# Moving three of eight probability transposes of the first mixers from TensorE to VectorE and DRAM, with GpSimd's normalisation and a new order of the queues

### Which function is being tuned?

```python
h = rmsnorm(x, g_pre_mix[l])
z = einsum('bsd,de->bse', h, w_in[l])      # queries, keys, values of four attentions
o_moba = moba_attention(qa, ka, va)        # with 256 rows: causal softmax attention
o_fox  = blocked_causal_attention(qb, kb, vb, HEAD_DIM ** -0.5, cum)
o_mla  = blocked_causal_attention(q_full, k_full, v_c, ...)   # keys and values from a latent
o_dil  = dilated_mixture(qd, kd, vd)       # three strided windows, mixed by their sums
y = einsum('bse,ed->bsd', concatenate([o_moba, o_fox, o_mla, o_dil]), w_out[l])
x = x + rmsnorm(y, g_post_mix[l])
```

### What does the change do?

It touches only the first mixers of the two layers (and, in the feed-forward parts, the counts that `blocked`, `stored` and `fetched` are compared with). The probabilities of M1, D0 and D1 are no longer transposed by TensorE. VectorE only forms the reciprocals of their sums; GpSimd multiplies (`weigh` on POOL); VectorE transposes 32x32 squares (`turn_probs`, 1024 elements per partition for M1 and D1, 512 for D0); SP stores them to a new DRAM tensor `held_p[t]` (512 KB for tile 1, 256 KB for tile 0) and fetches them back in four quarters. The products with the values read what was fetched. The copies `p_out` of the three items are gone.

All queues get a new order. TensorE forms the values of M1 only after `values_chunk(0, FV)`, those of D0 after `chunk(1, FQ0, 0)`, those of D1 after `values_chunk(1, FV)`. ScalarE takes over `k_turned` of M1 and D0 from VectorE. On SP the steps behind units 11 to 14 become, in this order: unit 12: store and fetch M1, store L0, store D0; unit 13: fetch L0, fetch D0; unit 14: store L1, fetch L1, store D1, fetch D1.

```diff
+            def store_p(l, n):
+                t = ITEM[n][1]
+                i = sent_p(l, n)
+                sp.wait_ge(blocked[t], i + 1)
+                if i:
+                    sp.wait_ge(fetched[t], 16 * i)
+                sp.dma_start(held_p[t], p_blocks[t]).then_inc(stored[t], 16)
+            def fetch_p(l, n):
+                t = ITEM[n][1]
+                i = sent_p(l, n)
+                sp.wait_ge(stored[t], 16 * (i + 1))
+                sp.dma_start(p_blocks[t].rearrange("p (q n) -> p q n", q=4),
+                             held_p[t].rearrange("(q c) (b n) -> (c b) q n", q=4, b=4)).then_inc(fetched[t], 16)
...
-                    if u == 11:
+                    if u == 12:
+                        store_p(l, M1)
+                        fetch_p(l, M1)
                         store_qk(l, L0)
-                    elif u == 12:
+                        store_p(l, D0)
+                    elif u == 13:
                         fetch_qk(l, L0)
-                    elif u == 13:
+                        fetch_p(l, D0)
+                    elif u == 14:
                         store_qk(l, L1)
-                    elif u == 14:
                         fetch_qk(l, L1)
+                        store_p(l, D1)
+                        fetch_p(l, D1)
...
+            def weigh(n, l):
+                t = ITEM[n][1]
+                pool.wait_ge(recd, 8 * l + n + 1)
+                pool.tensor_tensor(probs[t], probs[t], rec(n).unsqueeze(2).broadcast_to([P, H, P * (t + 1)]), ALU.mult
+                                   ).then_inc(p_norm, 1)
...
                 latent_query_rope(0, l)
+                weigh(M1, l)
+                weigh(D0, l)
                 latent_query_rope(1, l)
+                weigh(D1, l)
...
+            def turn_probs(n, l):
...
+                dve.wait_ge(p_norm, 8 * l + n + 1)
...
+                flat = probs[t].rearrange("p h s -> p (h s)")
+                V.transpose(p_blocks[t].rearrange("p (b k c) -> p b k c", b=4, c=32),
+                            flat.rearrange("p (k c b) -> p b k c", c=32, b=4)).then_inc(blocked[t], 1)
```

VectorE's queue in the mixer, the part that changes (the removed lines and the new ones):

```diff
                 maxima(M1, l)
-                k_turned(D0, l)
                 refill(b + 4)
                 mask(D0, l)
-                weigh(M1, l)
                 maxima(D0, l)
-                lo(b + 5 + W, 0)
-                p_out(M1, l)
+                inverse(M1, l)
+                refill(b + 5)
+                turn_probs(M1, l)
+                rotate_dil(1, l)
+                turn_qk(L0, l)
                 dil_weights(D0, l)
                 dil_sums(D0, l)
-                weigh(D0, l)
-                lo(b + 5 + W, 1)
-                heads_lo(M1, l)
-                rotate_dil(1, l)
-                heads_lo(D0, l)
-                turn_qk(L0, l)
+                inverse(D0, l)
                 lo(b + 6 + W, 0)
                 lo(b + 6 + W, 1)
+                turn_probs(D0, l)
+                refill(b + 7)
                 mask(D1, l)
                 maxima(D1, l)
-                lo(b + 7 + W, 0)
-                lo(b + 7 + W, 1)
+                turn_qk(L1, l)
                 dil_weights(D1, l)
                 dil_sums(D1, l)
-                weigh(D1, l)
-                turn_qk(L1, l)
+                inverse(D1, l)
+                heads_lo(M1, l)
                 mask(L0, l)
                 maxima(L0, l)
-                p_out(D1, l)
                 lo(b + 8 + W, 0)
+                dve.wait_ge(p_norm, 8 * l + D1 + 1)
                 weigh(L0, l)
                 lo(b + 8 + W, 1)
-                heads_lo(D1, l)
+                turn_probs(D1, l)
+                heads_lo(D0, l)
```

TensorE's queue:

```diff
                 values_chunk(0, DV, 5)
-
-                turn_p(M1)
                 chunk(1, DQ0, 1, 3)
...
-                values(M1)
-
-                chunk(0, FQ0, 0, 6, lambda: turn_p(D0))
...
-                values(D0)
+                chunk(0, FQ0, 0, 6)
                 pe.wait_ge(rope_d[1], 3 * l + 3)
+                pe.wait_ge(masked, 8 * l + D0 + 1)
                 turn_qk(D1)
                 ups(1)
...
                 chunk(0, FQ0, 1, 6)
                 values_chunk(1, DV, 5)
                 values_chunk(0, FV, 7)
...
+                values(M1)
                 scores(L0)
-                turn_p(D1)
...
                 turn_qk(F0)
                 chunk(1, FQ0, 0, 6)
...
+                values(D0)
+                pe.wait_ge(masked, 8 * l + D1 + 1)
+                scores(F0)
+                chunk(1, FQ0, 1, 6)
+
+                turn_p(L0)
...
+                out_part(0, OUT_M, M0, True, False)
...
+                values(L0)
+                scores(L1)
+                out_part(0, OUT_D, D0, False, False)
+
+                values_chunk(1, FV, 7)
...
                 values(D1)
...
                 turn_p(F0)
...
+                out_part(0, OUT_L, L0, False, False)
                 values(F0)
```

More of the change, by code:

```diff
@@ L166, with moved_p, moved_rank, sent_p @@
 ITEM = [("moba", 0), ("moba", 1), ("dil", 0), ("dil", 1), ("mla", 0), ("fox", 0), ("mla", 1), ("fox", 1)]
-T1_ORDER = {M1: 0, D1: 1, L1: 2, F1: 3}
-T0_ORDER = {M0: 0, D0: 1, L0: 2, F0: 3}
 QK_ORDER = {M0: 0, M1: 1, D0: 2, D1: 3, F0: 4, F1: 5}
+VAL = {M0: 0, M1: 1, D0: 2, L0: 3, D1: 4, F0: 5, L1: 6, F1: 7}
 PIECES1 = [("q", L0), ("k", L0), ("q", L1), ("k", L1)]
-def build(nc, A, held, held_piece, held_qk, held_x, out):
+MOVED_P = (M1, D0, D1)
+def moved_p(n):
+    return sum(1 for m in MOVED_P if ITEM[m][1] == ITEM[n][1])
+def moved_rank(n):
+    return sum(1 for m in MOVED_P if m < n and ITEM[m][1] == ITEM[n][1])
+def sent_p(l, n):
+    return (NJ + moved_p(n)) * l + moved_rank(n)
+def sent_f(F, t):
+    return NJ * F + sum(1 for m in MOVED_P if ITEM[m][1] == t) * min(F + 1, LAYERS)
+def stayed(n, tiles=(0, 1)):
+    return sum(1 for m in range(n) if m not in MOVED_P and ITEM[m][1] in tiles)
+STAYED, STAYED1 = stayed(8), stayed(8, (1,))
+def build(nc, A, held, held_piece, held_qk, held_x, held_p, out):
     with ExitStack() as ctx:
@@ L529, in value_bank, with p_moved @@
         def value_bank(n):
-            return T(1, 256) if n in (L1, F1) else D(1, 1, 256)
+            return T(1, 256) if n in (D1, L1, F1) else D(1, 1, 256)
         def turned_before(n):
-            return sum(1 + ITEM[m][1] for m in range(n))
+            return sum(1 + ITEM[m][1] for m in range(n) if m not in MOVED_P)
+        TURNS_P = turned_before(8)
+        p_blocks = [trail[:, 768:1280], inner[:, 0:4, :].rearrange("p a n -> p (a n)")]
+        def p_moved(n, e, h):
+            t = ITEM[n][1]
+            if t == 0:
+                return p_blocks[0].rearrange("p (q h s) -> p h q s", q=4, h=H)[:, h]
+            return p_blocks[1].rearrange("p (q h e s) -> p h e q s", q=4, h=H, e=2)[:, h, e]
         block = ctx.enter_context(nc.Block())
@@ L547, in store @@
             def store(t, F, j):
[L548 removed]
+                n = sent_f(F, t) + j
                 sp.wait_ge(blocked[t], n + 1)
[L550 to L551 removed]
+                sp.wait_ge(fetched[t], 16 * n)
                 sp.dma_start(held[t], blocks(t)).then_inc(stored[t], 16)
             def fetch(t, F, j):
[L556 removed]
+                sp.wait_ge(stored[t], 16 * (sent_f(F, t) + j + 1))
                 if NJ * F + j:
@@ L1815, in mask @@
                 earlier = [i for i in range(n) if ITEM[i][1] == t]
-                if earlier:
-                    dve.wait_ge(p_turned, 12 * l + turned_before(earlier[-1] + 1))
+                if earlier and earlier[-1] in MOVED_P:
+                    dve.wait_ge(blocked[t], sent_p(l, n))
+                elif earlier:
+                    dve.wait_ge(p_turned, TURNS_P * l + turned_before(earlier[-1] + 1))
                 if n in (M0, D0):
@@ L2804 @@
     held_qk = [nc.dram_tensor(f"held_qk{i}", (P, 384), F32, kind="Internal").ap() for i in range(2)]
+    held_p = [nc.dram_tensor(f"held_p{t}", (P, 512 * (1 + t)), F32, kind="Internal").ap() for t in range(2)]
     held_x = [nc.dram_tensor(f"held_x{t}", (P, 512), F32, kind="Internal").ap() for t in range(2)]
-    build(nc, args, held, held_piece, held_qk, held_x, out)
+    build(nc, args, held, held_piece, held_qk, held_x, held_p, out)
     r = run_bass_kernel_spmd(nc, [arrays], core_ids=[0])
```

112 lines of the change are left out of this document (57 added, 55 removed).

### Where does the old version spend its time?

How to read it: one execution, slowest core, us unless ns; L and a number is a source line. 1 busy time by engine, 2 the same in 40 slices (tenths; PEclk the granted TensorE clock), 3 DMA queues, 4 the chain that set the end, 5 groups by cost and what they waited for, 6 DMA issues and landing times.

```text
span 1738.6 us, 22208 instructions
## 1 busy us (share of the span) xinstructions
PE 1728.0 (99%) x8141; PEld 1434.5 (83%) x8141; DVE 1222.5 (70%) x1583; ACT 928.7 (53%) x1438; POOL 102.6 (6%) x257
## 2 busy tenths in 40 slices
PE   8999999999999999999999999999999999999998
PEld 7888888888888888888888888888888888888887
DVE  8977656888666766567976766676656797676665
ACT  6665445666544554455564554455445556455443
POOL 5110000201000000001000100000000100010000
PEclk9999999999999999999999999999999999999999
DMA  8548776665877678868775677777786777658773
GB/s 268 154 148 252 232 227 209 187 182 161 244 231 224 211 239 253 251 207 265 229 256 194 199 239 231 224 223 236 244 253 219 256 225 261 202 187 240 234 222 122
DMA packets 343516, 384.45 MB, mean 221 GB/s; under 512 B 90128, under 2 KB 273968, under 8 KB 343152
## 3 DMA queue, kind: packets, MB, share of 16 engines
q1 hardware_dynamic: 340928, 375.29, 69.0%
q0 software_dynamic: 2176, 7.75, 1.5%
q10 hardware_dynamic: 304, 0.01, 0.0%
HBM read 353.62 MB, written 29.36 MB: 220 GB/s over the span
## 4 chain that ended last, share of the span: by engine, by line
PE 95%; DVE 2%; ACT 1%; DMA 1%; POOL 1%; issue 0%; DVEq 0%; POOLq 0%; ACTq 0%
PE Dp L2263 29%; PE Gp L2263 19%; PE Tp L2263 19%; PE Dp L2231 8%; PE Dp L2232 8%; PE Dp L2233 8%; PE Dp L2283 1%; PE Gp L2471 1%; ACT Z L1218 1%; DVE wlo L1472 0%; PE Tp L2246 0%; DMA bfor<-in_b_forget 0%; PE Gp L2480 0%; DVE Z L1863 0%; PE Dp L2493 0%; DMA posi<-in_positions 0%
## 5 line engine op out<-in xcount | busy, mean ns | idle before, releaser
L1472 DVE TENSOR_TENSOR wlo<-raw,whi 128x1024 fp32r<-128x1024 f32 (+1 forms) x608 | 712.6, 1208 | 278.1 <-ACT whi L969 277.9
L969 ACT ACTIVATE whi<-raw 128x1024 fp32r<-128x1024 f32 (+1 forms) x608 | 607.6, 1045 | 377.3 <-PE Dp L2263 123.3
L2263 PE MATMUL Dp<-whi,a_hi 128*128 128x512 f32 (+1 forms) x668 | 179.7, 391 | 0.5 <-DVE a_lo L1544 0.4
L2263 PE MATMUL Dp<-whi,a_lo 128*128 128x512 f32 (+1 forms) x668 | 178.5, 388 | 0.0
L2263 PE MATMUL Dp<-wlo,a_hi 128*128 128x512 f32 (+1 forms) x668 | 177.2, 387 | 0.0
L2263 PEld LDWEIGHTS Dp<-wlo,a_hi 128*128 128x128 f32 x668 | 124.8, 188 | 25.6 <-DVE wlo L1472 0.4
L2263 PEld LDWEIGHTS Dp<-whi,a_lo 128*128 128x128 f32 x668 | 124.4, 188 | 24.9
L2263 PEld LDWEIGHTS Dp<-whi,a_hi 128*128 128x128 f32 x668 | 122.8, 188 | 26.4 <-issue 1.3
L2231 PE MATMUL Dp<-whi,b_hi 128*128 128x512 f32 (+1 forms) x364 | 144.5, 397 | 0.0
L2233 PE MATMUL Dp<-whi,b_lo 128*128 128x512 f32 (+1 forms) x364 | 141.5, 389 | 0.0
L2232 PE MATMUL Dp<-wlo,b_hi 128*128 128x512 f32 (+1 forms) x364 | 141.4, 389 | 0.0
(11 more groups left out here) (287 smaller groups left out, 2219.5 us busy)
## 6 DMA issues: line engine op xcount, KB each, us to landing
raw<-in_ffn_w_gate_up SPq DMA_DIRECT2D x176, 512.0 KB, 5.0
raw<-in_w_in SPq DMA_DIRECT2D x132, 512.0 KB, 4.9
raw<-in_ffn_w_down SPq DMA_DIRECT2D x88, 512.0 KB, 4.4
raw<-in_w_gate SPq DMA_DIRECT2D x44, 512.0 KB, 4.0
raw<-in_w_up SPq DMA_DIRECT2D x44, 512.0 KB, 5.1
raw<-in_w_down SPq DMA_DIRECT2D x44, 512.0 KB, 4.5
held<-Z SPq DMA_DIRECT2D x132, 128.0 KB, 4.4
Z<-held SPq DMA_DIRECT2D x132, 128.0 KB, 4.7
```

Of the source, the lines that this page charges most:

```text
L969: return nc.scalar.activation(whi[g % W][0:rows, c0:c0 + n], raw[g % R][0:rows, c0:c0 + n], ACT.Copy).then_inc(hi_done, 1)
L1472: return V.tensor_tensor(wlo[g % W][0:rows, c0:c0 + n], raw[g % R][0:rows, c0:c0 + n], whi[g % W][0:rows, c0:c0 + n].bitcast(F32), ALU.sub ...
L2263: return mm(bank, a[:, 4 * h + k, tile(t)], w[g % W][:, n * k:n * k + n], start=start, stop=stop, skip_group_check=True)
```

### How long did it take before?

| | |
|---|---|
| time, median of 3 runs | 1740.05 us (1739.87 to 1740.68) |
| span of the profiled execution, first to last instruction | 1738.6 us |
| TensorE busy | 1728.0 us, 99% |
| VectorE busy | 1222.5 us, 70% |
| ScalarE busy | 928.7 us, 53% |
| GpSimd busy | 102.6 us, 6% |
| granted TensorE clock | 1.000 of full speed |
| DMA queue of SyncE | 375.29 MB, 69.0% of 16 engines' span |

### What was expected?

TensorE, 99% busy, bounds the kernel; stalls of 2.1 + 0.5 + 1.2 less 2.1 saved and 0.1 for switches give +1.5 us per layer, +3.0 on 1740.05: 1743.1 us. Own range 1741 to 1745.5, with rivals 1735.5 to 1747.

### What happened to the run time?

Change in run time: +0.15%.

| | before | changed |
|---|---|---|
| median of 13 executions each, same chip | 1740.23 us (1739.67 to 1742.65) | 1742.44 us (1741.46 to 1748.1) |
| span of the profiled execution | 1738.6 us | 1740.6 us |
| TensorE busy | 1728.0 us | 1723.5 us |
| VectorE busy | 1222.5 us | 1227.9 us |
| GpSimd busy | 102.6 us | 118.7 us |

The ratio is 1.0015, with a 95% interval from 1.0008 to 1.0022: 2.2 us slower by the medians, 2.0 by the spans, where +3.0 had been forecast. The interval lies above 1, so the slowdown is real, but it is smaller than the 0.2% that the prediction had set as its bound. The slowest of the thirteen executions, 1748.1 us, is also the one with the lowest mean granted clock, 0.997 against 0.998 to 1.000 in the others.

The account below looks back on a forecast made before the run.

Parts of the forecast that it names:

- The sign: Whole kernel: slower, +3.0 us on the profiled span, 1738.6 to 1741.6 us.
- the mechanism: First mixers: GpSimd and VectorE exclude each other and SP's queue delays operands, so TensorE stalls; chance 0.40.
- the two places: TensorE idle before turning D1's queries and keys, 2.1 us, and before L0's scores, 1.2 us, per layer.
- Step 1: TensorE's wait for `rope_d[1]`: GpSimd's M1 multiplication holds VectorE 2.3 us, rotation ends at 64.6; stall 2.1 us per layer.
- Step 2: TensorE's wait for the split for `chunk(0, FQ0, 1)`, late on VectorE: stall 0.5 us per layer (0 to 1).
- step 3: TensorE's wait for L0's queries and keys, fetched behind D0's store: landing 79.4, stall 1.2 us per layer (0 to 4.9).
- What TensorE loses: Turning probabilities of M1, D1 (0.79 us each) and D0 (0.40), plus a 0.16 us wait: 2.14 us per layer.
- What was called covered: DRAM round trips of M1, D0 and D1 arrive before use, L1's exponentials about in time: costed at 0.
- The sum: Per layer 2.1 + 0.5 + 1.2 - 2.1, less about 0.1 for fewer product switches: +1.5 us.
- Rival A: Engines work side by side, GpSimd's long instruction not holding VectorE: 1737.0 us, or 1735.8 without remainders; chance 0.27.
- Rival B: DMAs behind D0's store land later than 4.1 us, 0.8 to 3.7 us more per layer: 1744.7 to 1750.5; chance 0.20.
- Rival C: VectorE's delays fall where TensorE has weights ready; only the rotation wait remains: 1740 us; chance 0.13.

Follow-up runs that it names:

- the last kernel above: Kernel before with only D1 moved, VectorE dividing, and D1's transposing put behind L0's masking, division and two splits: 1737.92 us, ratio 0.9989.
- the early-fetch kernel: Changed kernel with SyncE's fetch of L0 moved ahead of the store of D0: 1741.52 us, ratio 1.0011.
- both orders: Changed kernel with VectorE's rotation of D1 ahead of M1's transposing and the fetch of L0 ahead of D0's store: 1745.94 us, ratio 1.0034.
- both together: Changed kernel with GpSimd's M1 multiplication cut to 64 elements and the fetch of L0 ahead of D0's store: 1738.35 us, ratio 0.9991.

### Why was the prediction right?

The sign, the mechanism and the two places were right: 1742.4 measured, 1743.1 forecast, inside the narrow range of 1741 to 1745.5. That the time came within a microsecond owes something to luck: steps 1 and 2 were priced 0.7 us per layer too high, which step 3, 0.4 too low, hides in part, and the saving was 0.3 larger than forecast.

- **What TensorE loses.** Forecast 2.14 us per layer, 0.16 of it idle, and about 0.1 for fewer switches of kind; measured 2.10 us of busy time in layer 0 though 0.2 us of waiting hide in it, so 2.3. The part that the earlier trace rows had too small is D1's turning: it was priced like M1's, while the last kernel above shows that without it, and without the 0.16 us beside it, 1.25 us fell away, not 0.95. The prediction's "nothing" for reading the fetched operand in runs of 32 held: M1's products took 1.09 us, 1.10 before.
- **Step 1.** Forecast a stall of 2.1 us, measured 1.66 in either layer. The mechanism is shown (the hold of 1.47 us comes and goes with GpSimd's instruction). The term that was mis-sized is the hold: GpSimd's 1024 elements took 1.90, not the 2.3 us extrapolated from 64 elements, and VectorE stood for 1.47 of them, not for all, as GpSimd had begun 0.28 us earlier while VectorE waited for ScalarE. So the rotation ended at 63.67, not 64.6; TensorE came at 62.06, not 62.5, which gives half of that back; these 0.4 us are the 0.38 by which the profiled execution was early at 49 us.
- **Step 2.** Forecast 0.5 us, measured some 0.2, hidden in one row. D0's 512 elements held the pair of splits by 0.86 us (3.17 against 2.31), not 1.25.
- **Step 3.** Forecast 1.2 us, measured 1.58 and 1.69. Three terms were off and partly cancel: the last issue began at 73.94, not 75.3, TensorE was there at 77.1, not 78.1, and the landing took 4.7 us (4.8 in layer 1), not 4.1. What the step had not seen is a second cause just behind: had D0's store been out of the way, the fetch would still have waited for L0's own store, which stands behind M1's round trip. It is the early-fetch kernel that showed it, at 70.81 in place of 71.98, and it is what held the fetch in the kernel with the rotation first.
- **What was called covered** was covered: the products of M1, D0 and D1 have no wait in the changed kernel. D0's fetch began at 74.46 and landed 4.8 us later, at 79.3, 4.1 us ahead of its use at 83.37; the early fetch used all of that up, as it stored D0 2.7 us later and let TensorE come 1.5 us sooner.
- **The sum** of the steps was 3.8 us per layer of waiting against 2.24 saved; measured in layer 0 are 3.44 of waiting (1.66, 0.2, 1.58) against 2.58 saved (2.3 of work and all 0.28 us of idle time that the stretch had before), which is the shift of 0.86. Of the 0.3 us saved beyond the forecast, some 0.2 is work, which D1's turning can account for, and 0.1 idle time.
- **Rival A** fails by its premise: the engines do hold each other. Its price was not tested as it stands, as no kernel here takes away the hold at D0 (0.86 us) as well without giving VectorE the multiplications. It said that without any hold step 3 would leave 0.4 us and the time would be 1737.0; the kernel with the hold at M1 removed had 2.73 and 1.18 us there and took 1741.1. When TensorE comes earlier to a transfer that moves less, the time goes into the next wait.
- **Rival B** had part of the mechanism: the landing of L0's operands did take longer, 4.7 and 4.8 us against 4.1, less than the 0.8 us at which its price began. 0.6 of the 1.58 us at L0's scores are its own, and with the fetch ahead of D0's store the landing fell to 2.9. The time stayed below 1744.7, since the last issue went out 1.4 us sooner than forecast.
- **Rival C** (step 1 alone remains, 1740) was half right: step 2 was nearly covered, at 0.2 us, but step 3 was not.
- What the prediction did not name is the clock. The changed kernel's profiled execution kept it at 1.00 with two stalls of 1.6 us; the kernels with the rotation first, with both orders and with the cut multiplication each lost it once, for some 3 us, in one of their two layers.

### What carries over to other kernels?

Work that GpSimd takes off VectorE isn't free if both read SBUF: here 1.23 us were taken and 1.5 us of standing still given back; count the instruction's length in VectorE's time, unless VectorE works there with one SBUF input (0.67 us for a reduction, as before) or GpSimd only writes. Taking work from the engine that bounds (here TensorE) paid here where the engine that inherits it has slack in that very stretch: of three items moved, the one with nothing urgent behind it gave 1.27 us per layer, once its 2 us of transposing stood behind the short chain and not ahead of it. Where two waits follow each other on the bounding engine, measure both cures together: here each alone stayed 1.1 and 1.4 us above the kernel before, and both together came 1.6 below it. And before calling a later wait larger because the engine comes sooner, look whether the data came later, as it did with the rotation first.

### What did the runs show of the hardware that was not expected?

- After 2.73 and 2.80 us of idle TensorE the granted clock read 0.50 (1.2 GHz) for the next 3 us or so, and the eight small score products took 2.08 us, not 1.16. After idle times of 1.18 to 1.78 us between busy stretches it stayed at 1.00. But it fell also after 1.91 us (both orders, layer 1), and stayed at 1.00 after 3.13 us (rotation first, layer 1), so no length of a single gap separates the two outcomes. The eleven executions of the kernel with the cut multiplication range over 5 us (1738.53 to 1743.52). Their mean granted clock is 0.998 in five of the six above 1741.1 and 0.999 or 1.000 in all others, which agrees with a loss of clock in some executions; that it makes the whole spread was not shown.
- A fetch of 192 KB landed 4.7 us behind its issue with a 1 MB load and a 256 KB store just ahead of it, and after 2.9 us without them; the kernel before, with the load but not the store, had 4.1.
- GpSimd's multiplication of two SBUF operands took 1.90 us for 1024 elements where a line through one and 64 elements had given 2.3. Its memset of 1024 elements took 1.00 us, and no instruction of VectorE with two SBUF inputs was longer beside it.
- Three such multiplications against a busy VectorE took 3.04 us each: the hold goes both ways, over and over, and cost the kernel before 8.7 us though nothing waited for them.
